# First keys and decay/beta from raw activations, with row factors in a 4-column form

## What was changed

The high and low parts of x times the norm weight, without the row factor, are put where the high and low parts of the normalised tiles will lie later. The first keys and decay/beta are multiplied from them tile by tile, both halves, as x arrives; VectorE then multiplies both results by the row factor. ScalarE replaces each raw high part by the normalised one once the raw one has been used. The squares are all added on GpSimd, in one chain of seven adds a half, and one matmul a half gives the row sum. Mean plus epsilon is turned by four small matmuls into four columns (128 rows each), on which the square root and the reciprocal are taken; a diagonal of the factors times ones spreads them over the partitions again, in PSUM, and the normalised tiles read them there. The low parts of normalised tiles alternate between GpSimd and VectorE instead of two to one. The first key weights are loaded ahead of x, and half of the second keys goes ahead of the first query.

```diff
+SUM_BEFORE = {8: 0, 14: 1}
+TURN_BEFORE = {9: 0, 15: 1}
+SPREAD_BEFORE = {11: 0}
...
-    return d % 3 != 2
+    return d % 2 == 0
...
-        r_row = [work[4][:, HALF * f:HALF * (f + 1)] for f in range(2)]
+        ms_row = [dg_blk1[:, HALF * f:HALF * (f + 1)] for f in range(2)]
+        r_row = ms_row
+        r_diag = [dg_inv1[:, HALF * f:HALF * (f + 1)] for f in range(2)]
+        root_col = [small[:, 5, 4 * f:4 * f + 4] for f in range(2)]
+        r_col = [small[:, 6, 4 * f:4 * f + 4] for f in range(2)]
...
+        r_ps = ss_ps
+        ms_col = [pair3[:, HALF + 4 * f:HALF + 4 * f + 4] for f in range(2)]
...
+        def square_of(n):
+
+            return squares[n if n < KT else (n - KT + 1) % KT]
...
-        def pair_squares(eng, ops, f):
-
-            for i in range(PAIRS):
-                n = PAIRS * f + i
-                if n > 0:
-                    eng.wait_ge(paired, n)
-                eng.wait_ge(squared, 2 * n + 2)
-                ops.tensor_tensor(squares[2 * i], squares[2 * i], squares[2 * i + 1], ALU.add) \
-                    .then_inc(paired, 1)
...
-                    if unit == q_unit(0):
-                        sp_eng.wait_ge(h_ready, 2 * KT)
...
+                load(k_unit(0), t["w_k"][0])
+                sp_eng.dma_start(wab, t["wab"]).then_inc(wab_in, 16)
                 for f in range(2):
                     for i in range(4):
                         sp_eng.dma_start(x_raw[:, f, 2 * i:2 * i + 2, :], t["xT"][f][:, 2 * i:2 * i + 2, :]) \
                             .then_inc(x_in[4 * f + i], 16)
-                    if f == 0:
-                        load(k_unit(0), t["w_k"][0])
-                        sp_eng.dma_start(wab, t["wab"]).then_inc(wab_in, 16)
...
+                def sum_squares(f):
+
+                    for d in range(1, KT):
+                        n = KT * f + d
+                        pool.wait_ge(squared, n + 1)
+                        if d > 1:
+                            pool.wait_ge(summed, (KT - 1) * f + d - 1)
+                        nc.gpsimd.tensor_tensor(square_of(KT * f), square_of(KT * f), square_of(n), ALU.add) \
+                            .then_inc(summed, 1)
...
-                low(k_unit(0))
-                pair_squares(pool, nc.gpsimd, 1)
+                sum_squares(0)
+                sum_squares(1)
...
+                def raw_high(n):
+                    f, d = n // KT, n % KT
+                    act.wait_ge(x_in[4 * f + d // 2], 16)
+                    nc.scalar.activation(hT_hi[:, d, HALF * f:HALF * (f + 1)], x_raw[:, f, d, :], ACT.Copy,
+                                         scale=par[:, NORM_W + d:NORM_W + d + 1]).then_inc(raw_hi, 1)
...
                 def square(n):
                     f, d = n // KT, n % KT
-                    act.wait_ge(x_in[4 * f + d // 2], 16)
-                    if n >= KT and n % 2 == 0:
-                        act.wait_ge(ss_part, (n - KT) // 2 + 1)
-                    elif n >= KT:
-                        act.wait_ge(paired, (n - KT) // 2 + 1)
-                    nc.scalar.activation(squares[n % KT], x_raw[:, f, d, :], ACT.Square).then_inc(squared, 1)
+                    if KT <= n < 2 * KT - 1:
+                        act.wait_ge(summed, n - KT + 1)
+                    elif n == 2 * KT - 1:
+                        act.wait_ge(ss_part, 1)
+                    nc.scalar.activation(square_of(n), x_raw[:, f, d, :], ACT.Square).then_inc(squared, 1)
 
                 def row_root(f):
-                    act.wait_ge(mean_done, f + 1)
-                    nc.scalar.activation(r_row[f], r_row[f], ACT.Sqrt).then_inc(root_done, 1)
+                    act.wait_ge(ms_turned, f + 1)
+                    nc.scalar.activation(root_col[f], ms_col[f], ACT.Sqrt).then_inc(root_done, 1)
 
                 def h_high(n):
                     f, d = n // KT, n % KT
                     act.wait_ge(h_ready, n + 1)
+                    act.wait_ge(raw_used, n + 1)
...
+                act.wait_ge(const_in, 32)
+                nc.scalar.activation(small[:, 7, 4:5], consts[:, 0:1], ACT.Sqrt)
+                high(k_unit(0))
                 act.wait_ge(wab_in, 16)
                 nc.scalar.activation(wab_hi, wab, ACT.Copy).then_inc(wab_hi_done, 1)
-                high(k_unit(0))
-                row_root(0)
-                for n in range(KT, 2 * KT):
+                for n in range(2 * KT):
+                    raw_high(n)
+                    if n == KT + 3:
+                        row_root(0)
                     square(n)
-                for n in range(2 * KT):
-                    if n == NORM_AHEAD:
+                    if n >= KT + 6:
+                        h_high(n - KT - 6)
+                high(z_unit(0))
+                for n in range(2, 2 * KT):
+                    if n == 6:
                         row_root(1)
-                    if n == KT:
-                        high(z_unit(0))
                     h_high(n)
+                    if n == KT + 4:
+                        high(k_unit(1))
...
+                def raw_low(n):
+                    f, d = n // KT, n % KT
+                    cols = slice(HALF * f, HALF * (f + 1))
+                    dve.wait_ge(raw_hi, n + 1)
+                    nc.vector.scalar_tensor_tensor(out=hT_lo[:, d, cols], in0=x_raw[:, f, d, :],
+                                                   scalar=par[:, NORM_W + d:NORM_W + d + 1],
+                                                   in1=hT_hi[:, d, cols].bitcast(F32), op0=ALU.mult,
+                                                   op1=ALU.subtract).then_inc(raw_lo, 1)
+
+                def row_mean(f):
+                    dve.wait_ge(ss_part, f + 1)
+                    nc.vector.tensor_scalar(ms_row[f], ss_ps[f], 1.0 / D, EPS, ALU.mult, ALU.add).then_inc(mean_done, 1)
+
                 def row_scale(f):
-                    dve.wait_ge(ss_part, PAIRS * (f + 1))
-                    nc.vector.tensor_scalar(r_row[f], ss_ps[f], 1.0 / D, EPS, ALU.mult, ALU.add).then_inc(mean_done, 1)
                     dve.wait_ge(root_done, f + 1)
-                    nc.vector.reciprocal(r_row[f], r_row[f]).then_inc(r_done, 1)
+                    nc.vector.reciprocal(r_col[f], root_col[f]).then_inc(r_done, 1)
+                    dve.wait_ge(r_done, f + 1)
+                    nc.vector.tensor_tensor(r_diag[f].rearrange("p (c i) -> p c i", i=C),
+                                            ident.unsqueeze(1).to_broadcast([P, 4, C]),
+                                            r_col[f].unsqueeze(2).to_broadcast([P, 4, C]), ALU.mult) \
+                        .then_inc(r_diag_done, 1)
 
                 def h_norm(n):
                     f, d = n // KT, n % KT
                     if d == 0:
-                        dve.wait_ge(r_done, f + 1)
-                        dve.wait_ge(const_in, 32)
+                        dve.wait_ge(r_spread, f + 1)
                     if n >= 4:
                         wait_low(dve, n - 4)
                     nc.vector.scalar_tensor_tensor(out=h32[n % 4], in0=x_raw[:, f, d, :],
-                                                   scalar=par[:, NORM_W + d:NORM_W + d + 1], in1=r_row[f],
+                                                   scalar=par[:, NORM_W + d:NORM_W + d + 1], in1=r_ps[f],
                                                    op0=ALU.mult, op1=ALU.mult).then_inc(h_ready, 1)
...
+                def row_keep(f):
+                    dve.wait_ge(r_spread, f + 1)
+                    nc.vector.tensor_copy(r_row[f], r_ps[f]).then_inc(r_kept, 1)
+
+                def ab_scale():
+                    for f in range(2):
+                        dve.wait_ge(raw_used, KT * (f + 1))
+                        dve.wait_ge(r_kept, f + 1)
+                        nc.vector.tensor_tensor(abT[:, HALF * f:HALF * (f + 1)], ab_ps[f], r_row[f][0:2 * NH, :],
+                                                ALU.mult).then_inc(ab_copied, 1)
+
+                def key_scale():
+                    dve.wait_ge(projected[k_unit(0)[0]], k_unit(0)[1] + 1)
+                    for f in range(2):
+                        cols = slice(HALF * f, HALF * (f + 1))
+                        nc.vector.tensor_tensor(pp[0][:, cols], pp[0][:, cols], r_row[f], ALU.mult) \
+                            .then_inc(k_scaled, 1)
...
-                pair_squares(dve, nc.vector, 0)
+                low(k_unit(0))
+                dve.wait_ge(const_in, 32)
+                for n in range(KT):
+                    raw_low(n)
+                raw_low(KT)
+                row_mean(0)
+                raw_low(KT + 1)
+                raw_low(KT + 2)
                 row_scale(0)
-                for n in range(2 * KT):
-                    if n == NORM_AHEAD:
-                        row_scale(1)
+                raw_low(KT + 3)
+                raw_low(KT + 4)
+                raw_low(KT + 5)
+                h_tile(0)
+                raw_low(KT + 6)
+                h_tile(1)
+                raw_low(KT + 7)
```

(130 more changed lines are left out.)

## What the kernel has to compute

```python
h = x * lax.rsqrt(jnp.mean(x * x, axis=-1, keepdims=True) + EPS) * norm_w     # S=1024, D=1024
proj = jnp.einsum('bsd,de->bse', h, w_in)
lru_x, lru_z, dn_qkv, dn_z, dn_b, dn_a = jnp.split(proj, SPLITS, axis=-1)
...   # RG-LRU on lru_x, 8 blocks of 128, gated norm with silu(lru_z)
q, k, v = jnp.split(jax.nn.silu(causal_dwconv(dn_qkv, dn_conv_w)), ...)      # 8 heads of 128, width-4 conv
q, k = l2norm(q) * 128 ** -0.5, l2norm(k)
beta = jax.nn.sigmoid(dn_b)
g = -jnp.exp(dn_A_log) * jax.nn.softplus(dn_a + dn_dt_bias)
o = gated_delta_rule(q, k, v, g, beta)
...   # gated norm with silu(dn_z), concatenation, output projection, residual
return rmsnorm(x + y @ w_out, final_norm_w)
```

## Where the time went without the edit

| what | value |
|---|---|
| time, median of 3 runs | 614.55 us (609.63 to 654.75) |
| the profiled execution's own time | 610.68 us |
| its span on the slowest core (cores 604.7 to 608.9) | 608.9 us |
| busy: TensorE, VectorE, ScalarE, GpSimd | 542.7, 404.2, 340.4, 269.2 us |
| mean granted TensorE clock, both dies | 0.958, 0.959 |
| TensorE busy in 0 to 50 us | 27.9 us (0.21, 6.61, 6.76, 4.42, 9.87 by tens) |
| TensorE busy in 50 to 100 us | 48.6 us (10.00, 10.00, 9.80, 8.84, 9.94) |
| granted clock in 0 to 50 us, by tens | 1.00, 0.97, 0.68, 0.83, 0.66 |

### Its profile

How to read it: one execution, slowest core, us unless ns; L and a number is a source line. 1 busy time by engine, 2 the same in 40 slices (tenths; PEclk the granted TensorE clock), 3 DMA queues, 4 the chain that set the end, 5 groups by cost and what they waited for, 6 DMA issues and landing times.

```text
span 608.9 us, 8753 instructions; the slowest of 8 cores (604.7 to 608.9 us)
## 1 busy us (share of the span) xinstructions
PE 542.7 (89%) x3295; PEld 418.0 (69%) x3295; DVE 404.2 (66%) x696; ACT 340.4 (56%) x536; POOL 269.2 (44%) x217
## 2 busy tenths in 40 slices
PE   3569999999999889999999898899999999998883
PEld 1235778788878767666666566777877878786661
DVE  1797568877898996787777857655456465545323
ACT  3633466664565462777777838365555554654531
POOL 0765342435243549898677723353113031223340
PEclk9779999999999979999999979999999999996995
DMA  8502337644664412231211010315211310141300
GB/s 201 198 0 71 104 107 182 148 136 106 177 187 121 122 45 78 78 113 43 59 44 53 1 43 0 86 36 154 76 46 44 120 46 7 42 139 36 104 1 34
DMA packets 38457, 51.49 MB, mean 85 GB/s; under 512 B 25552, under 2 KB 27024, under 8 KB 38416
## 3 DMA queue, kind: packets, MB, share of 16 engines
q1 hardware_dynamic: 38416, 50.94, 30.2%
HBM read 47.22 MB, written 3.70 MB: 84 GB/s over the span
## 4 chain that ended last, share of the span: by engine, by line
PE 58%; DVE 12%; ACT 10%; DMA 7%; POOL 6%; issue 5%; SPq 1%; ACTq 0%; POOLq 0%; DVEq 0%
PE pp L1444 18%; PE pp L1466 10%; POOL w_lo L579 6%; PE pair L1663 4%; PE pair L1546 4%; PE pair L1482 4%; PE pair L1783 3%; PE pp L1592 3%; DMA w_raw<-in_w_q 3%; DMA work<-in_w_q 3%; PE pair L1799 3%; ACT w_hi L672 3%; PE pp L1508 2%; DMA keys<-in_wab 2%; PE pair L1804 2%
## 5 line engine op out<-in xcount | busy, mean ns | idle before, releaser
L579 POOL TENSOR_TENSOR w_lo<-w_raw,w_hi 128x1024 fp32r<-128x1024 f32 x33 | 79.0, 2394 | 169.1 <-ACT w_hi L672 169.1
L1444 PE MATMUL pp<-hT_hi,w_hi 128*128 128x512 f32 x256 | 106.0, 414 | 7.6 <-DVE hT_lo L1018 3.7
L1444 PE MATMUL pp<-hT_hi,w_lo 128*128 128x512 f32 x256 | 101.5, 397 | 0.0
L1444 PE MATMUL pp<-hT_lo,w_hi 128*128 128x512 f32 x256 | 100.9, 394 | 0.0
L579 POOL TENSOR_TENSOR w_lo<-work,w_hi 128x1024 fp32r<-128x1024 f32 x16 | 38.2, 2386 | 89.5 <-ACT w_hi L672 89.5
L857 ACT ACTIVATE work<-pair 128x128 f32<-128x128 f32 x64 | 17.8, 279 | 91.5 <-PE pair L1799 91.5
L1444 PEld LDWEIGHTS pp<-hT_hi,w_hi 128*128 128x128 f32 x256 | 48.8, 191 | 26.0 <-issue 7.5
L672 ACT ACTIVATE w_hi<-w_raw 128x1024 fp32r<-128x1024 f32 x41 | 43.3, 1056 | 29.9 <-PE pp L1444 14.3
L1466 PE MATMUL pp<-hT_hi,w_hi 128*128 128x512 f32 x128 | 55.9, 436 | 2.3 <-DVE work L1074 1.5
L1444 PEld LDWEIGHTS pp<-hT_lo,w_hi 128*128 128x128 f32 x256 | 48.8, 191 | 10.9 <-issue 1.7
L1444 PEld LDWEIGHTS pp<-hT_hi,w_lo 128*128 128x128 f32 x256 | 49.0, 191 | 10.3
(11 more groups left out here) (230 smaller groups left out, 1329.3 us busy)
## 6 DMA issues: line engine op xcount, KB each, us to landing
work<-in_w_o SPq DMA_DIRECT2D x11, 512.0 KB, 3.9
grams<-in_xT SPq DMA_DIRECT2D x8, 512.0 KB, 12.4
w_raw<-in_w_k SPq DMA_DIRECT2D x8, 512.0 KB, 4.4
w_raw<-in_w_z SPq DMA_DIRECT2D x8, 512.0 KB, 5.1
work<-in_w_z SPq DMA_DIRECT2D x8, 512.0 KB, 3.9
work<-gc_rows SPq DMA_DIRECT2D x8, 512.0 KB, 6.8
w_raw<-in_w_x SPq DMA_DIRECT2D x8, 512.0 KB, 4.0
w_raw<-in_w_v SPq DMA_DIRECT2D x8, 512.0 KB, 4.2
```

The source lines that it names most:

```text
L579: nc.gpsimd.tensor_tensor(w_lo[buf][:], w_raw[RAWS[unit][0]][:], w_hi[buf][:].bitcast(F32), ALU.subtract).then_inc(lo_split[buf], 1)
L1444: mm = nc.tensor.matmul(dst[:, cols], w[buf][:, d * P:(d + 1) * P], h[:, d, cols], start=(r == 0), stop=(r == PASSES * KT - 1))
```

## A guess before measuring

The normalised tiles on VectorE, not TensorE, were to set the opening stage's end. TensorE 12 us ahead but small weights only 6.6 gave 7 to 11 us, less possible half clock: about 9 of 611, so 602 us, range 593 to 611.

## Timing with the edit

Run time went up by 0.84%.

The changed kernel took 617.31 us (median of 13 runs, 614.39 to 637.8) against 613.26 us for the kernel before on the same chip (13 runs). In some executions the cores of one die, or of both, are granted a lower clock and take some per cent longer, and the ratios in this document leave these executions out. The ratio to the kernel before is 1.0084, 95% interval 1.0057 to 1.0111: slower by about 5 us, where 602 us, faster by 1.5%, had been forecast. The profiled execution spans 617.4 us on its slowest core (the cores lie between 608.5 and 617.4; before, between 604.7 and 608.9).

What follows compares the result with a forecast made beforehand.

Steps and rivals of the forecast that it cites:

- forecast gain of 9 us: Whole kernel: 7 to 11 us saved, less a possible half-clock spell, taken as about 9 of 611 us.
- The raw tiles run from 11 to 39 us: Start of the kernel: raw tiles feed first keys and decay/beta from about 11 to 39 us, one per 1.3 to 1.7 us.
- The multiply by a factor in PSUM costs about 0.7 us, the raw subtracts 1.4, the other subtracts 1: VectorE's tile work: 16 multiplies at 0.7 us instead of 1.39, 16 raw subtracts at about 1.4, eight subtracts at about 1.
- The last tile is done at about 56 us: End of the normalised tiles: VectorE's subtracts, multiplies and some 7 us of other work and waits end at about 56 us.
- Before that TensorE can do half of the second keys, so it is 12 us ahead: TensorE before the last tile: some 5.6 us of second keys done early, putting it 12 us ahead.
- forecast end of the first query: First query on TensorE, after the last normalised tile: ends at about 60 us instead of 66.6.
- A possible spell at half clock: TensorE after the gap before the first query: a possible deduction from the 7 to 11 us gain, given no size.
- The small weights keep a lead of 6.6 us: Small weights, passing singly through one buffer (copy 1.05, subtract 2.4 us): only 6.6 us ahead, against TensorE's 12.
- The way to the slower side: VectorE's multiply stays at 1.4 us or more, last tile at 64 us, gate series holds TensorE: 616 us.

## Review

### Why the prediction was wrong

The forecast was 602 us; the kernel took 617.3 and was 0.84% (about 5 us) slower than before.

**Main cause.** The change moves TensorE's work on the first keys and decay/beta, which used to run while the normalised tiles were made, ahead of them. The tiles come no earlier (the last one's low part is done at 59.9 us, in the kernel before at 55.7), so TensorE stands nearly empty: 3.24 of 14 us busy from 47 to 61 us. The one piece of work meant for this gap, half of the second keys, couldn't start, since it overwrites the PSUM half that holds decay/beta, and VectorE scales that only after the last tile. TensorE waited 6.4 us on it (the keys' split weights, which it needs as well, were ready only 1.8 us sooner). With this multiply moved up the ratio fell from 1.0084 to 1.0038, and with the second keys' weights split early as well to 1.0017 (0.9987 to 1.0048): about 4.1 of the 5 us. The rest is within what the runs can tell.

Tiles that come earlier shrink the same loss: without VectorE's 16 raw subtracts, or with GpSimd's adds of squares cut to one column, the last tile came 3.5 to 4 us earlier and the ratio was 1.0023 and 1.0003. So the shares do not add up; the loss is a filler that stands behind tiles that are late. And freeing the filler does not explain the forecast gain of 9 us: with both moved up the kernel was only level with the one before. In that run's trace (means over the cores) the last tile was done at 61.1 and the first query at 67.3 us, where 56 and 60 had been forecast.

Point by point:

- *The raw tiles run from 11 to 39 us.* They began at 11.2 and ended at 46.1 us. ScalarE stood 5.1 us on the first root with the squares and later raw tiles behind it, and TensorE stood 2.5 us on GpSimd's last add and 1.6 us on the second mean with the last raw tile behind them. Mis-sized by 7 us. (Sixteen tiles at the stated 1.3 to 1.7 us would end at 32 to 38 us, so 39 was already beyond its own terms.)
- *The multiply by a factor in PSUM costs about 0.7 us, the raw subtracts 1.4, the other subtracts 1.* Right: 0.739, 1.397 and 1.040 us. The Trainium skill (SBUF — State Buffer, "SBUF: two separate sides") has VectorE operations with two SBUF inputs share an exclusively held port with GpSimd operations that read SBUF. The traces agree: the raw subtract, with two SBUF inputs, took 0.75 us once GpSimd's adds were cut to a column and 1.40 beside them, while the multiply with the row factor in PSUM took 0.74 us both with the whole adds and with the cut ones. In the kernel before, with both inputs in SBUF, it had taken 1.39 us.
- *The last tile is done at about 56 us.* It was 59.9. The terms were near and their sum was wrong: 22.4 us of raw subtracts, 11.2 of multiplies, 8 of other subtracts and 7 of the rest are 48.6 us, which from a first raw subtract at about 10 us end near 59, not 56. Measured, the first began at 10.4 us, the three groups took 41.6 us (21.7, 11.6, 8.3), and all the rest, waits included, 7.9 us. In the groups is a last subtract of 2.70 instead of 0.69 us, beside a GpSimd subtract of the second keys' weights. What the sum also hides is that VectorE waits for the row factor: the first normalised tile started at 34.0 us (23.1 before). Without the 16 raw subtracts, 21.7 us of work, the first started only 3.5 us earlier (30.7 for 34.3, means over the cores) and the last was done 3.5 us earlier (56.7 for 60.2).
- *Before that TensorE can do half of the second keys, so it is 12 us ahead.* This is the step that failed first. The wait for decay/beta's PSUM half stands in the changed lines, and I left out whose work it waits for. The half ran from 61.1 to 69.8 us, after the tiles. The forecast end of the first query, 60 us, became 72.6: 3.9 us of it come from the tiles and 8.6 from these keys. Even with the multiply and the weights' split moved up these keys began only at 57.8 us (mean), because TensorE's gate quarter ahead of them waits for the tiles.
- *A possible spell at half clock.* It came: granted clock 0.51 from 50 to 60 us, after a stretch with little work, and 0.64 in the next ten. The 24 matmuls, 14 of them at half clock, took 8.6 us, with the gap filled by matmuls nobody reads 5.8, and the ratio then was 1.0048. The Trainium skill (TensorE: Matmul & The Clock Gate, "What's actually happening") says that the throttled clock is the default and activity lifts it. Both traces agree that activity lifts it: the matmuls went from one every 0.43 us to one every 0.23 us in the midst of the keys, and in the filled gap the granted clock stayed at 1.00.
- *The small weights keep a lead of 6.6 us.* The buffer was rightly named and wrongly used: it doesn't only limit a lead, it takes away one that TensorE has elsewhere. From the first query's end to the second's the changed kernel needed 16.8 us, 3.7 of them idle, though TensorE was busy 4.8 us less than before (13.06 against 17.90 us, in 18.1 us). And the first query alone brought forward by 4.5 us gave nothing (ratio 1.0084), since TensorE's own work then ended the stretch.
- *The way to the slower side: the multiply stays at 1.4 us and the gate series holds TensorE, 616 us.* The time was close, the mechanism was not: the multiply took 0.74 us, and TensorE had no wait for the gate series; its waits of over 1 us from 40 us on were for the PSUM half, the tiles, the second mean and the small weights.

### What to carry to other kernels

Work that can start early is often what covers something else; before moving it, list what the engine will run in its old place, and follow every wait of that filler to its last producer, PSUM reuse included. When an engine's own work and a serial chain of buffers end within a few microseconds of each other, moving one alone can give nothing, so judge by a landmark at which both have met. Here the second query's lateness against the kernel before agreed with the ratio within 1.6 us in all seven kernels, while the first query's was 3.2 us off where the query alone was moved.

### What was unexpected of the hardware

In these traces the length of a VectorE operation beside GpSimd follows GpSimd's operation more than its own. VectorE's 128 x 512 subtract, 0.69 us when nothing stood beside it, is recorded with 2.70 us where GpSimd's 128 x 1024 weight subtract (2.35 us) had begun 0.2 us before it. That was so in the traces of the changed kernel and of all six kernels made from it (2.69 to 2.80 us on every core), and each time VectorE's ended 0.5 us after GpSimd's, as if it had done nothing until then. In the kernel before, one of seven 128 x 72 operations of VectorE took 2.43 us beside such a GpSimd subtract (2.40 us), and the typical one 0.23. Beside GpSimd's 128 x 512 subtracts the 128 x 512 subtract took 1.1 us in the changed kernel and 1.76 in the one before. One long GpSimd operation beside a short VectorE one on the critical path thus cost 2.0 us. In the changed kernel it met the very last tile, so about half of the tile's 3.9 us over the forecast; in the run that split the second keys' weights early it met a tile in the middle. No run moved it away from the tiles, so what it costs at the end is not shown.
